# Mamba-2 heads: running sums A spread over partitions by DMA from a DRAM scratch, causal mask moved into the scores

## The chip, the cores and the metric

The kernel runs on one core of a Trainium2 chip. The metric is the device time of one execution in microseconds (us), as a median over runs. A trace shows one profiled execution: for each engine (PE = TensorE matmul, PEld = its weight load, DVE = VectorE, ACT = ScalarE, POOL = GpSimd, SP = SyncE, which here issues most DMAs) when each instruction ran. An engine's name with a q (SPq, ACTq) is its sequencer, where DMAs are issued.

## The reference

One inference step of one layer: a projection `w_in`, an HGRN2 branch and a Mamba-2 (SSD) branch beside each other, their gated sum through `w_out`, a layer norm, a mixture of 32 experts (top 4), and a second layer norm. There are 256 prompt tokens and 8 samples of 4 tokens, 288 columns in all. The change lies in the SSD branch, for its 32 heads of 64 channels in 4 groups (8 heads share B and C):

```python
acum = jnp.cumsum(dtc * a, axis=1)                       # A: running sum over the tokens, one row per head
seg = jnp.exp(jnp.where(causal, acum[:, :, None] - acum[:, None], -jnp.inf))
cb = jnp.einsum('btgn,bsgn->btsg', cc, bc)
w = cb[..., None] * seg * dtc[:, None]
y_intra = jnp.einsum('btsgr,bsgrp->btgrp', w, xc)
```

For every head, a matrix of weights W[s, t] = scores[s, t] x exp(A[t] - A[s]) for t >= s (a sample's tokens see only that sample) is multiplied with x. A falls with t, because `a` is negative, so A[t] - A[s] is at most 0 where t >= s, and positive in the part that the mask cuts away.

## The kernel before

Each engine has one program written out by hand, and semaphores order them. In the second block, PE works through the SSD branch, and between its pieces it does filler projections: products of `w_in` chunks with the transposed inputs (`project(i)`, 16 matmul instructions, and `rows_of`, by whole or half rows). Until filler 34 all of these use one PSUM bank, number 7, so `project(i)` waits (`bank_free`, line 1769) until ACT has copied filler i-1 (`evacuate`, line 1005).

Ahead of the stage in question lies a loop over the 8 sample states (`for b in range(NB)`). GpSimd decays each state (line 936), DVE adds the update (1350), SP stores it (777), PE transposes it and reads it out, and ACT copies the transposed state (1065) and evacuates two fillers. At b = 7, ACT also does HGRN's last exponentials (1081 to 1084).

Then comes the stage of the 16 pairs of heads (PE from line 1890). Source tokens s lie on the 128 partitions; the columns of a head's matrix are 32 for the samples, 128 for prompt tokens t in the second half against s in the second half, and 256 for all prompt t against s in the first half, together SC = 416. The running sums are there in two forms: `av`, with s on the partitions, and as rows by head, `ats`. Each head needs its row of A on all partitions:

- DVE splits `ats` into three bf16 parts, stacked on 96 partitions as `ax` (lines 1335 to 1343).
- PE spreads head n's row over all partitions with a bf16 matmul against a selecting column `m3` (line 1900), and adds the mask `neg` (0 or -1e30) with another one through the identity (line 1901). Each head has one of PSUM banks 0 to 3.
- ACT takes three exponentials per head out of PSUM, with -A[s] as the bias (`nav`, lines 1097 to 1099), into one of 6 buffers `wbuf`.
- DVE multiplies `wbuf` with the scores `cbm` of the group (line 1399).
- PE multiplies the pair's weights with x dt (lines 1911 to 1916). The 32 sample columns also carry an identity on partitions 32 to 63, which adds the part from the old states.
- DVE adds the skip term (`ysk`, 1406) and gates it (`ynT`, 1409); ACT squares it (1111); DVE sums the squares of a group (1417); PE adds these over the partitions (`squares_of`).

In iteration i, PE spreads pair i, multiplies pair i-2 and does a filler: `project(20 + i)` for i < 8, then half rows of `rows_of` for i = 8 to 17. ACT's iteration i has pair i's exponentials first, then a square, and the filler's evacuation last. `then_inc` and `wait_ge` on `r_ab`, `r_e`, `r_W`, `r_y`, `r_yc` and `r_z` tie the engines together. Behind the loop, PE transposes HGRN's keys and goes on with the HGRN branch.

The experts come last. SP loads their weights through a ring of 9 buffers (`piece`, line 818): the first two pieces once HGRN's outputs are transposed (`h_nc`), the others once PE has freed a buffer (`m_f`).

Of the kernel before, what the change touches and what calls it, by code (L numbers as in the profile page):

```python
# [28 lines left out]
HH = 8  # L29
# [60 lines left out]
def build(nc, x_prompt, x_sample, state_hgrn, state_ssm, state_conv, hg_lower_bounds, w_in, hg_norm_w, hg_proj,  # L90
# [10 lines left out]
    def S(name):  # L101
        return ctx.enter_context(nc.semaphore(name))
# [12 lines left out]
    with ctx:  # L115
# [349 lines left out]
        part = at("part", 152.25, [32, T], BF16)  # L465
        ax = at("ax", 206.5, [96, SC], BF16)
        identb = at("identb", 187.25, [P, P], BF16)
        m3 = at("m3", 187.5, [96, SH], BF16)
        eA = at("eA", 187.625, [P, HPG])
        neg = at("neg", 102, [P, T], BF16)  # L470
        dsk = at("dsk", 103.25, [P, XT_])
        WB = 6
        wbuf = [at(f"wbuf{i}", 41.5 + 1.625 * i, [P, SC]) for i in range(WB)]
# [21 lines left out]
        qs = at("qs", 51.25, [P, HH, 32])  # L495
# [44 lines left out]
        q_cz = S("score_padding_cleared")  # L540
# [3 lines left out]
        q_neg = S("causal_mask_ready")  # L544
# [9 lines left out]
        r_wz = S("head_weights_cleared")  # L554
        r_hp = S("final_state_ready")
        r_hc = S("final_state_copied")
        r_a3 = S("A_parts_ready")
        r_ab = S("head_A_spread")
# [193 lines left out]
        with nc.Block() as block:  # L752
# [159 lines left out]
            def _(pool):  # L912
                g = nc.gpsimd
                pstep.on(pool)
                pstep(g.memset(cbm[:, :, 0:32], 0.0))
                g.tensor_copy(cbm[32:64, :, 0:32], ident[32:64, 32:64].unsqueeze(1).broadcast_to([32, SG, 32])).then_inc(q_cz, 1)
                pool.wait_ge(q_cz, 1)
# [5 lines left out]
                pstep(g.tensor_copy(identb[:], ident[:]))  # L923
# [3 lines left out]
                pstep(g.memset(neg[:], 0.0))  # L927
                for cols in (slice(32, T - P), slice(T - P, T)):
                    pstep(g.tensor_scalar(neg[:, cols], tri[:], -1.0, 1e30, ALU.add, ALU.mult))
                g.tensor_scalar(neg[0:32, 0:32], smask[:], -1.0, 1e30, ALU.add, ALU.mult).then_inc(q_neg, 1)  # L930
# [8 lines left out]
                pool.wait_ge(q_h[1], 64)  # L939
                pool.wait_ge(q_h[2], 64)  # L940
                for w in wbuf:
                    g.memset(w[:, 0:32], 1.0).then_inc(r_wz, 1)
# [58 lines left out]
            def _(act):  # L1001
# [34 lines left out]
                a.copy(ats[:], ps[0:32, 5, 0:T])  # L1036
# [4 lines left out]
                act.wait_ge(q_cz, 1)  # L1041
# [4 lines left out]
                for i in range(2, 4):  # L1046
                    evacuate(i)
                for j in range(3):
# [37 lines left out]
                act.wait_ge(r_wz, WB)  # L1086
                act.wait_ge(q_h[0], 64)
                act.wait_ge(q_h[1], 64)
                for i in range(NPAIR + 3):
                    if i < NPAIR:  # L1090
                        if i >= WB // 2:

                            act.wait_ge(r_y, i - WB // 2 + 1)
# [188 lines left out]
            def _(dve):  # L1282
# [14 lines left out]
                for q in range(SG):  # L1297
                    v.tensor_copy(sm4[32 * q:32 * q + 32, :], smask[:])
                    v.tensor_copy(bs2[32 * q:32 * q + 32, :], bsel[:])
                for i in range(3):  # L1300
                    last = v.tensor_copy(m3[32 * i:32 * i + 32, :], ident[0:32, 0:SH])
# [33 lines left out]
                for i in range(3):  # L1335

# [1009 lines left out]
```

## Time and profile before

| | us |
|---|---|
| median of 3 runs (lowest to highest) | 1577.08 (1576.64 to 1578.52) |
| the profiled execution's own time | 1575.55 |
| its span in the trace | 1573.6 |
| PE busy in the span | 1498.5 |
| DVE, ACT, POOL busy | 471.6, 281.0, 108.9 |

The span is what lies between the first and the last instruction of the trace; the time also has what is around it. A busy PE is not yet a PE at its peak, since matmuls are pipelined. The chain of waits follows the work that ended last back from the end, at each step to what released it. In the timeline a row is a run of like instructions: start, duration, engine, line, operation, result <- inputs, shapes, count, and in brackets how long the engine had been idle and what ended that. The granted clock (PEclk) is the share of TensorE's full speed of 2.4 GHz; 0.50 is 1.2 GHz.

### The profile page before, as it was taken

The numbers are of one execution on the slowest core, as the hardware profiler recorded it, in microseconds if no ns is written. First come the engines' busy times: TensorE is split into PE (matmuls) and PEld (weight loads), VectorE is DVE, ScalarE is ACT, GpSimd is POOL, SyncE is SP. The second block draws the span as 40 slices with busy tenths as digits, with TensorE's granted clock in tenths as the row PEclk, the third lists the DMA queues.
The fourth block names the chain that finished last, engine by engine and source line by source line (L and its number), as shares of the span: only waits on it lengthen the run. The fifth ranks groups of instructions, "written<-read, shape, count | busy, mean of one in ns | idle before, by whom it ended". The sixth has DMA issues, their size and how long they took to land.

```text
span 1573.6 us, 21055 instructions
## 1 busy us (share of the span) xinstructions
PE 1498.5 (95%) x8291; PEld 763.3 (49%) x8291; DVE 471.6 (30%) x915; ACT 281.0 (18%) x649; POOL 108.9 (7%) x105
## 2 busy tenths in 40 slices
PE   9999999999998999899999999999899899998896
PEld 7777777655676775333333333333333333333332
DVE  2652554457350026311221122121121121121123
ACT  1222435532120003201010010100100100100102
POOL 1001221001050602000000000000000000000000
PEclk9999999999999999999999999999999999999999
DMA  6345485317238854999999999999999999999994
GB/s 204 107 157 172 153 249 188 107 59 231 87 120 253 293 218 176 382 429 427 428 428 425 429 428 427 426 428 426 429 426 428 428 427 429 424 429 427 427 427 198
DMA packets 102894, 501.83 MB, mean 319 GB/s; under 512 B 7223, under 2 KB 43615, under 8 KB 78079
## 3 DMA queue, kind: packets, MB, share of 16 engines
q1 hardware_dynamic: 100938, 499.37, 79.4%
q8 instruction: 77, 1.26, 0.3%
q10 hardware_dynamic: 1864, 1.08, 0.3%
q14 instruction: 15, 0.12, 0.0%
HBM read 484.76 MB, written 15.67 MB: 318 GB/s over the span
## 4 chain that ended last, share of the span: by engine, by line
PE 65%; DMA 19%; DVE 5%; issue 2%; ACT 1%; DVEq 0%; SPq 0%; ACTq 0%
PE ps L2281 20%; DMA wGU<-in_w_gu 18%; PE ps L2286 11%; PE ps L1786 11%; PE ps L1799 3%; PE ps L2099 3%; PE ps L2239 2%; PE ps L2113 2%; PE ps L2126 2%; PE ps L2220 1%; DVE up L1687 1%; DVE up L1689 1%; DVE act_values L1690 1%; DMA ringS<-in_ssd_proj 1%; PE ps L1862 1%
## 5 line engine op out<-in xcount | busy, mean ns | idle before, releaser
L2281 PE MATMUL ps<-wGU,xe 128*64 128x512 f32 x2048 | 459.5, 601 | 35.0 <-DMA wGU<-in_w_gu 23.0
L2281 PEld LDWEIGHTS ps<-wGU,xe 128*64 128x64 f32 x2048 | 146.0, 138 | 331.0 <-issue 281.4
L2286 PE MATMUL ps<-wD,aT 128*64 128x512 f32 x1024 | 226.8, 595 | 6.3 <-ACT aT L1255 6.3
L1786 PE MATMUL ps<-xT,ring 128*128 128x288 f32 x704 | 179.5, 410 | 2.3 <-PEq L199 2.1
L1786 PEld LDWEIGHTS ps<-xT,ring 128*128 128x128 f32 x704 | 130.7, 190 | 41.3 <-issue 4.3
L2286 PEld LDWEIGHTS ps<-wD,aT 128*64 128x64 f32 x1024 | 70.6, 137 | 140.4 <-issue 128.0
L1687 DVE TENSOR_SCALAR up<-ps 128x512 f32<-128x512 f32 x32 | 22.1, 692 | 384.4 <-PE ps L2261 384.4
L1249 ACT ACTIVATE sg<-ps 128x512 f32<-128x512 f32 x32 | 19.1, 598 | 543.9 <-PE ps L2261 543.9
L1693 DVE COPY ysb<-ps 64x512 f32<-64x512 f32 x32 | 22.2, 694 | 282.3 <-PE ps L2290 282.3
L391 PE MATMUL ps<-xT,ring 128*128 128x288 f32 x320 | 78.1, 407 | 0.0
L2099 PE MATMUL ps<-ynT,ringS 128*128 128x288 f32 x256 | 65.1, 418 | 4.7 <-issue 4.2
L391 PEld LDWEIGHTS ps<-xT,ring 128*128 128x128 f32 x320 | 60.6, 190 | 17.1 <-issue 0.5
L2099 PEld LDWEIGHTS ps<-ynT,ringS 128*128 128x128 f32 x256 | 50.1, 196 | 19.7 <-issue 4.7
L2239 PE MATMUL ps<-ysb,gT 128*128 128x512 f32 x128 | 59.4, 606 | 0.0
L1799 PE MATMUL ps<-ring,xT 128*128 128x512 f32 x128 | 58.2, 600 | 0.0
L1260 ACT COPY ysb<-ps 64x512 f32<-64x512 f32 x32 | 18.5, 578 | 221.1 <-PE ps L2290 221.1
L1670 DVE TENSOR_TENSOR yacc<-yacc,ps 128x512 f32<-128x512 f32 x60 | 41.3, 689 | 25.9 <-PE ps L2239 25.9
L2205 PE MATMUL ps<-hp,psel 128*64 128x512 bf16 x396 | 48.6, 379 | 0.2 <-DVE hp L1649 0.2
L2239 PEld LDWEIGHTS ps<-ysb,gT 128*128 128x128 f32 x128 | 22.9, 189 | 35.1 <-issue 35.1
L1799 PEld LDWEIGHTS ps<-ring,xT 128*128 128x128 f32 x128 | 23.4, 190 | 25.8 <-issue 25.3
L936 POOL TENSOR_TENSOR hst<-hst,dec 128x2048 f32<-128x2048 f32 x8 | 29.1, 3642 | 89.3 <-PE ps L1862 89.3
L2205 PEld LDWEIGHTS ps<-hp,psel 128*64 128x64 bf16 x396 | 23.1, 109 | 19.7 <-DVE hp L1649 0.4
(483 smaller groups left out, 1391.6 us busy)
## 6 DMA issues: line engine op xcount, KB each, us to landing
wGU<-in_w_gu SPq DMA_DIRECT2D x128, 2048.0 KB, 36.2
wD<-in_w_down SPq DMA_DIRECT2D x64, 2048.0 KB, 36.2
ring<-in_w_in SPq DMA_DIRECT2D x21, 2048.0 KB, 9.0
out<-hst SPq DMA_DIRECT2D x8, 1024.0 KB, 5.9
ringS<-in_ssd_proj SPq DMA_DIRECT2D x4, 2048.0 KB, 13.2
out<-Sb SPq DMA_DIRECT2D x2, 2048.0 KB
ring<-in_hg_proj SPq DMA_DIRECT2D x2, 2048.0 KB, 8.5
ring<-in_w_out SPq DMA_DIRECT2D x2, 2048.0 KB, 8.4
```

The costliest lines, as they stand in the source:

```text
L391: last = m.matmul(ps[:, 4 + mt, 0:T], ring[n][:, k, mt * P:(mt + 1) * P], xT[:, k, :], start=(k == 0), stop=(k == KD - 1))
L1670: v.tensor_tensor(y, y, p, ALU.add).then_inc(m_sa, 1)
L1687: dstep(v.tensor_scalar(up[:], ps[:, B_U, :], LIMIT + 1.0, 1.0 - LIMIT, ALU.min, ALU.max))
L1786: last = m.matmul(ps[:, b, 0:T], ring[c % 2][:, k, n * P:(n + 1) * P], xT[:, k, :], start=(k == 0), stop=(k == KD - 1))
L1799: last = m.matmul(ps[:, b, :], xT[:, k, t0:t0 + rows], ring[c % 2][:, k, :], start=(k == 0), stop=(k == KD - 1))
L2099: last = m.matmul(ps[:, 7 - c % 2, 0:T], ringS[n % 2][:, k, (c % 2) * P:(c % 2) * P + P], ynT[:, k, :], start=(k == 0), stop=(k == XT_ - 1))
L2113: last = m.matmul(ps[:, 4 + c % 2, 0:T], ring[n][:, k, (c % 4) * P:(c % 4) * P + P], onT[:, k, :], start=(k == 0), stop=(k == HH - 1))
L2126: last = m.matmul(ps[:, b, :], mT[:, k, t0:t0 + rows], ring[n][:, k, :], start=(k == 0), stop=(k == KD - 1))
L2205: last = m.matmul(ps[half[h], B_X, :], psel[:, t, :], hp0[t][:, i, CW * h:CW * h + CW], start=False, stop=(t == 1 and i == 2))
L2239: return m.matmul(ps[:, bank, :], gT[:, t * P:(t + 1) * P], ysb[j % 2][:], start=True, stop=True)
L2281: last = m.matmul(ps[half[h], bank, :], xe[:, f, hx, :], wgu[n][:, k, col + CW * h:col + CW * h + CW], start=(i == 0 and k == 0), stop=False)
L2286: last = m.matmul(ps[half[h], B_Y, :], aT[:, k, i - 4, :], wdn[n][:, k, CW * h:CW * h + CW], start=(i == 4 and k == 0), stop=False)
```

## The change

A no longer goes over PE. ACT writes the rows `ats` to a DRAM scratch, by head and in the order of the columns (three DMAs). Later, a DMA for each pair reads its two rows of 384 columns back, repeated for all 128 partitions, straight into one of 4 buffers `wbuf` (`spread(k)`, on ACT's queue); one DMA more fetches the sample columns of all heads, repeated for 32 partitions, into `ws`.

The mask is multiplied into the scores once, by GpSimd, instead of being added to the exponents. So that the exponentials of what is masked can't overflow, DVE first limits A[t] to A[s] with a minimum (`bound(k)`, two passes per pair; for the samples one minimum and one subtraction for all heads). ACT takes four exponentials per pair, from SBUF, with -A[s] as the bias, and one for all sample columns. DVE multiplies a pair's weights with the scores in one pass of 768 columns, and the samples' in four passes at the start.

On PE the bf16 matmuls go, and with them DVE's splits, `ax`, `m3`, `neg` and `identb`, and GpSimd's clearing of buffers. GpSimd copies the identity into `ws` behind the last state's decay. PE's y matmuls keep their sizes. ACT issues the sample DMA and those of pairs 0 and 1 at b = 7 of the state loop, behind waits for the stores of states 5 and 6 (whose buffers they overwrite), and that of pair i+2 behind pair i's exponentials, from i = 2 on behind a wait for y(i-2).

```diff
 # ACT, before the state loop
-                a.copy(ats[:], ps[0:32, 5, 0:T])
+                a.copy(ats[:], ps[0:32, 5, 0:T]).then_inc(r_aw, 1)
...
+                act.wait_ge(r_aw, 1)
+                act.dma_start(rows_p[:, 0:P], ats[:, P:2 * P]).then_inc(r_aw, 16)
+                act.dma_start(rows_p[:, P:3 * P], ats[:, 0:2 * P]).then_inc(r_aw, 16)
+                act.dma_start(rows_s, ats[:, 2 * P:T]).then_inc(r_aw, 16)
...
+                def spread(k):
+                    act.dma_start(wbuf[k % WB][:].rearrange("p r t -> p (r t)"), row(rows_p[2 * k:2 * k + 2, :].rearrange("r t -> (r t)"))).then_inc(r_ap[k % 2], 16)
...
+                    if b == NB - 1:
+                        act.wait_ge(r_aw, 1 + 48)
+                        act.wait_ge(q_h[1], 64)
+                        act.wait_ge(q_h[2], 64)
+                        act.dma_start(ws[0:32].rearrange("p h t -> p (h t)"), rows_s.rearrange("h t -> (h t)").partition_broadcast(32)).then_inc(r_aw, 16)
+                        spread(0)
+                        spread(1)
                     evacuate(I_Z + 2 * b + 1)
 # ACT, the stage
                 act.wait_ge(q_h[0], 64)
-                act.wait_ge(q_h[1], 64)
+                act.wait_ge(r_se, 1)
+                a.activation(ws[0:32], ws[0:32], ACT.Exp).then_inc(r_e, 1)
                 for i in range(NPAIR + 3):
                     if i < NPAIR:
-                        for n in (2 * i, 2 * i + 1):
-                            act.wait_ge(r_ab, n + 1)
-                            w, e = wbuf[n % WB], ps[:, n % 4, :]
-                            a.activation(w[:, T - P:SC], e[:, T - P:SC], ACT.Exp, bias=nav[:, 0, n:n + 1])
-                            a.activation(w[:, 32:T - P], e[:, 32:T - P], ACT.Exp, bias=nav[:, 1, n:n + 1])
-                            a.activation(w[0:32, 0:32], e[0:32, 0:32], ACT.Exp, bias=nav[0:32, 2, n:n + 1]).then_inc(r_e, 1)
+                        act.wait_ge(r_se, i + 2)
+                        for r in range(2):
+                            n, w = 2 * i + r, wbuf[i % WB][:, r, :]
+                            a.activation(w[:, P:3 * P], w[:, P:3 * P], ACT.Exp, bias=nav[:, 0, n:n + 1])
+                            last = a.activation(w[:, 0:P], w[:, 0:P], ACT.Exp, bias=nav[:, 1, n:n + 1])
+                        last.then_inc(r_e, 1)
+                        if i + 2 < NPAIR:
+                            if i == 1:
+                                act.wait_ge(r_in, NB)
+                            if i >= 2:
+                                act.wait_ge(r_y, i - 1)
+                            spread(i + 2)
 # DVE, the stage
+                dve.wait_ge(r_aw, 1 + 64)
+                own = av[0:32, 2, :].unsqueeze(2).broadcast_to([32, SH, 32])
+                dstep(v.tensor_tensor(ws[0:32], ws[0:32], own, ALU.min))
+                v.tensor_tensor(ws[0:32], ws[0:32], own, ALU.subtract).then_inc(r_se, 1)
+                def bound(k):
+                    dve.wait_ge(r_ap[k % 2], 16 * (k // 2 + 1))
+                    for t, at_ in ((0, P), (1, 0)):
+                        w = wbuf[k % WB][:, :, at_:at_ + P]
+                        last = v.tensor_tensor(w, w, av[:, t, 2 * k:2 * k + 2].unsqueeze(2).broadcast_to([P, 2, P]), ALU.min)
+                    last.then_inc(r_se, 1)
+                bound(0)
+                dve.wait_ge(q_neg, SG + 2)
+                dve.wait_ge(r_e, 1)
+                for q in range(SG):
+                    part = ws[0:32, HPG * q:HPG * q + HPG, :]
+                    last = v.tensor_tensor(part, part, cbm[0:32, q, 0:32].unsqueeze(1).broadcast_to([32, HPG, 32]), ALU.mult)
+                last.then_inc(r_W, 1)
                 for i in range(NPAIR + 5):
                     if i < NPAIR:
-                        for n in (2 * i, 2 * i + 1):
-                            dve.wait_ge(r_e, n + 1)
-                            w = wbuf[n % WB]
-                            v.tensor_tensor(w[:], w[:], cbm[:, n // HPG, :], ALU.mult).then_inc(r_W, 1)
+                        if i + 1 < NPAIR:
+                            bound(i + 1)
+                        dve.wait_ge(r_e, i + 2)
+                        w = wbuf[i % WB][:]
+                        v.tensor_tensor(w, w, cbm[:, i // 4, 32:SC].unsqueeze(1).broadcast_to([P, 2, SC - 32]), ALU.mult).then_inc(r_W, 1)
 # GpSimd
+                pool.wait_ge(q_cm, SG)
+                for q in range(SG):
+                    scores = cbm[:, q, 32:T].rearrange("p (c t) -> p c t", c=2)
+                    g.tensor_tensor(scores, scores, tri[:].unsqueeze(1).broadcast_to([P, 2, P]), ALU.mult).then_inc(q_neg, 1)
+                g.tensor_tensor(cbm[0:32, :, 0:32], cbm[0:32, :, 0:32], smask[:].unsqueeze(1).broadcast_to([32, SG, 32]), ALU.mult).then_inc(q_neg, 1)
...
+                pool.wait_ge(r_dc, NB)
+                g.tensor_copy(ws[32:64], ident[32:64, 32:64].unsqueeze(1).broadcast_to([32, SH, 32])).then_inc(q_neg, 1)
 # PE
-                    if i < NPAIR:
-                        if i >= 2:
-                            pe.wait_ge(r_e, 2 * i - 2)
-                        for n in (2 * i, 2 * i + 1):
-                            m.matmul(ps[:, n % 4, 0:SC], m3[:, n:n + 1].broadcast_to([96, P]), ax[:], start=True, stop=False)
-                            m.matmul(ps[:, n % 4, 0:T], identb[:], neg[:], start=False, stop=True).then_inc(r_ab, 1)
                     k = i - 2
...
-                        pe.wait_ge(r_W, 2 * k + 2)
+                        pe.wait_ge(r_W, k + 2)
```

## Rows read from the trace of the kernel before

**Rows 1.** Page, busy time and share of the span by engine.

```profile
PE 1498.5 (95%) x8291; PEld 763.3 (49%) x8291; DVE 471.6 (30%) x915; ACT 281.0 (18%) x649; POOL 108.9 (7%) x105
```

**Rows 2.** Chain of waits in order of time: start, us, what.

```profile
486.53 4.24 issue
490.77 33.81 PE ps L2099 x128
...
540.56 15.79 PE ps L2099 x64
...
1031.21 36.73 DMA wGU<-in_w_gu
```

**Rows 3.** Timeline at the start of the stage.

```profile
246.78 12.33 SPq L777 DMA_DIRECT2D out<-hst  x2
...
252.35 1.07 ACT L1065 COPY hT<-ps 128x512 f32<-128x512 f32 x2
...
256.42 2.29 DVE L1350 TENSOR_TENSOR hst<-hst,ps 128x2048 f32<-128x2048 f32 x1 [7.86 <-POOL hst L936]
...
258.82 0.10 PEld L1900 LDWEIGHTS ps<-ax,m 96*128 96x128 bf16 x1 [0.89 <-issue]
...
258.91 2.79 DVE L1387 TENSOR_TENSOR xdt<-ps,eA 32x512 f32<-32x512 f32 x4 [0.20 <-PE ps L1879]
...
262.18 0.29 ACT L1084 ACTIVATE dl<-dl 128x128 f32<-128x128 f32 x1
...
264.36 4.15 PE L1786 MATMUL ps<-xT,ring 128*128 128x288 f32 x16 [0.25 <-ACT qT L1014]
...
268.34 0.34 PE L1900 MATMUL ps<-ax,m 96*128 96x416 bf16 x1
...
269.04 0.30 PE L1912 MATMUL ps<-wbuf,xdt 64*64 64x32 f32 x4
```

**Rows 4.** Timeline, first y matmuls of pairs 1, 12, 13 and 14.

```profile
274.76 0.30 PE L1912 MATMUL ps<-wbuf,xdt 64*64 64x32 f32 x4
...
334.52 0.30 PE L1912 MATMUL ps<-wbuf,xdt 64*64 64x32 f32 x4
...
339.80 0.30 PE L1912 MATMUL ps<-wbuf,xdt 64*64 64x32 f32 x4
...
344.46 0.30 PE L1912 MATMUL ps<-wbuf,xdt 64*64 64x32 f32 x4
```

**Rows 5.** Lines 1399, 1097 (ns least/median/most, starts) and a timeline row of 1126.

```profile
L1399 DVE TENSOR_TENSOR wbuf<-wbuf,cbm x32: 584/593/594, 263.8 to 341.5; 128x416 f32<-128x416 f32 x32
L1097 ACT ACTIVATE wbuf<-ps,nav x32: 449/453/481, 262.4 to 340.6; 128x256 f32<-128x256 f32 x32
362.33 1.17 ACT L1126 ACTIVATE cbm<-cbm 128x1152 f32<-128x1152 f32 x1
```

**Rows 6.** DMAs: state stores to landing, lines 896 and 829, one issue.

```profile
out<-hst SPq DMA_DIRECT2D x8, 1024.0 KB, 5.9
DMA to landing us min/median/max: 4.6/4.6/4.6
DMA to landing us min/median/max: 10.3/10.3/10.3
1548.45 0.42 SPq L896 DMA_DIRECT2D lnb<-in_ln_b  x1
```

**Rows 7.** Window behind the gap: us, busy by engine, granted clock, DMA.

```profile
490.70:495.50 4.80, 4.73 (x10) 3.48 (x11) 0.00 (x0) 0.00 (x0) 0.00 (x0) 0.50 1.10 358
```

**Rows 8.** DVE beside GpSimd: line 1409 (ns), and timeline rows.

```profile
L1409 DVE TENSOR_TENSOR ynT<-ynT,ysk x16: 457/457/3431, 271.7 to 351.3; 128x288 f32<-128x288 f32 x16
350.81 3.62 POOL L947 TENSOR_TENSOR xdt<-xdt,dtmp 128x2048 f32<-128x2048 f32 x1 [94.07 <-PE ps L1916]
432.88 3.75 POOL L951 TENSOR_TENSOR vm<-vts,bs 128x1024 f32<-128x1024 f32 x2 [74.65 <-PE ps L2047]
433.49 0.42 DVE L1497 TENSOR_TENSOR ots<-ps,gts 128x256 f32<-128x256 f32 x1 [7.34 <-ACT junk L1165]
```

More of the change, by code:

```diff
@@ L464, in build @@
         ats = at("ats", 151, [32, T])
[L465 to L468, printed above, removed]
+        rows_p = nc.dram_tensor("prompt_A_rows", [SH, SC - 32], F32, kind="Internal").ap()
+        rows_s = nc.dram_tensor("sample_A_rows", [SH, 32], F32, kind="Internal").ap()
         eA = at("eA", 187.625, [P, HPG])
-        neg = at("neg", 102, [P, T], BF16)
         dsk = at("dsk", 103.25, [P, XT_])
-        WB = 6
-        wbuf = [at(f"wbuf{i}", 41.5 + 1.625 * i, [P, SC]) for i in range(WB)]
+        WB = 4
+        wbuf = [at(f"wbuf{i}", kb, [P, 2, SC - 32]) for i, kb in enumerate((41.5, 44.5, 47.5, 81))]
+        ws = at("ws", 52, [64, SH, 32])
         sqa = [at(f"sqa{i}", 88 + 1.125 * i, [P, T]) for i in range(2)]
@@ L494, in build @@
         ufin = at("ufin", 92, [P, HH, P])
-        qs = at("qs", 51.25, [P, HH, 32])
+        qs = at("qs", 50.75, [P, HH, 32])
         U = [at(f"U{i}", kb, [P, 4, 4, P]) for i, kb in enumerate((144, 52.5))]
@@ L543, in build @@
         q_cmk = S("masked_C_ready")
-        q_neg = S("causal_mask_ready")
+        q_neg = S("scores_masked_then_identity_ready")
         r_bm = S("masked_B_ready")
@@ L553, in build @@
         r_w = S("weighted_x_ready")
-        r_wz = S("head_weights_cleared")
         r_hp = S("final_state_ready")
         r_hc = S("final_state_copied")
-        r_a3 = S("A_parts_ready")
-        r_ab = S("head_A_spread")
+        r_aw = S("A_rows_written_then_sample_rows_loaded")
+        r_ap = [S(f"pair_A_rows_loaded{i}") for i in range(2)]
+        r_se = S("exponents_bounded")
         r_e = S("head_decays_ready")
@@ L1298, in _ @@
                     v.tensor_copy(sm4[32 * q:32 * q + 32, :], smask[:])
-                    v.tensor_copy(bs2[32 * q:32 * q + 32, :], bsel[:])
-                for i in range(3):
-                    last = v.tensor_copy(m3[32 * i:32 * i + 32, :], ident[0:32, 0:SH])
+                    last = v.tensor_copy(bs2[32 * q:32 * q + 32, :], bsel[:])
                 dstep(last)
@@ L1334, in _ @@
                 mask(0)
-                for i in range(3):
-                    dstep(v.tensor_copy(part[:], ats[:]))
-                    v.tensor_copy(ax[bands[i], 0:32], part[:, 2 * P:T])
-                    v.tensor_copy(ax[bands[i], 32:T - P], part[:, P:2 * P])
-                    last = v.tensor_copy(ax[bands[i], T - P:SC], part[:, 0:2 * P])
-                    if i < 2:
-                        dstep(v.tensor_tensor(ats[:], ats[:], part[:], ALU.subtract))
-                last.then_inc(r_a3, 1)
                 for b in range(NB):
@@ L1907, in _ @@
                             pe.wait_ge(r_yc, k - 1)
[L1908 removed]
+                        pe.wait_ge(r_W, k + 2)
                         y = ps[:, 4 + k % 2, :]
[L1910 to L1916 removed]
+                        half = [(slice(64 * r, 64 * r + 64), wbuf[k % WB][:, r, :], ws[:, 2 * k + r, :], slice(P * k + 64 * r, P * k + 64 * r + 64)) for r in range(2)]
+                        for p, w, w2, x in half:
+                            m.matmul(y[p, 2 * P:T], xdt[0:64, 2, x], w2, start=True, stop=False)
+                        for p, w, w2, x in half:
+                            m.matmul(y[p, 0:2 * P], xdt[:, 0, x], w[:, P:3 * P], start=False, stop=False)
+                        for p, w, w2, x in half:
+                            last = m.matmul(y[p, P:2 * P], xdt[:, 1, x], w[:, 0:P], start=False, stop=True)
                         last.then_inc(r_y, 1)
@@ L1944, in _ @@
                 pe.wait_ge(h_k, 2)
-                pe.wait_ge(r_e, 2 * NPAIR)
                 for j in range(4):
```

30 lines of the change are left out of this document (1 added, 29 removed).

## Prediction

> **What bounds the kernel now.** I read the page's busy shares first, then the chain of waits, then the timeline of the stretch that the diff touches. PE is busy for 95% of the span [rows 1], so the question is only where PE's order stands on the chain. In the chain [rows 2] the stage of the pairs, which lies between 258.8 and 352 us, is PE from end to end; at 1031 us the chain changes to the expert weights' DMA. What SP loads for the experts is released by events behind this stage (the first pieces wait for the transposed HGRN outputs, later ones for PE's use of a buffer), so I let a shift of the stage's end pass to the end of the kernel one to one; the opposite is a rival below.
>
> I call y(k) the six small matmuls of pair k, starting at line 1912, and project(n) the filler projection in between. In the timeline [rows 3] PE enters the stage at 258.82 us, the second project starts at 264.36 and y(0) at 269.04. Later [rows 4]: y(1) at 274.76, 5.72 behind y(0); y(13) 5.28 behind y(12); and y(14) only 4.66 behind y(13), because no spread of A is left to do in that iteration. This last step is the change in small: the same half row of fillers, the same y, without the four bf16 matmuls.
>
> **Part 1, the bf16 spreads leave PE.** 64 matmuls go (lines 1900 and 1901, two pairs of them in each of 16 iterations). 5.28 - 4.66 = 0.62 us for an iteration [rows 4]. Between y(0) and y(15) there are 13 iterations with a spread (i = 3 to 15): 13 x 0.62 = 8.1 us. Ends: the distance from line 1900's first start of iteration 2 to y(0) is 0.70 [rows 3], so at most 9.1; at least 6.8, if an iteration gives 0.52 because the next weight load loses its cover. The three groups before y(0) count in part 2.
>
> **Part 2, the start of the stage.** PE has one filler bank here, so the second project waits until ACT has copied the first. ACT copies it in iteration 0 behind its exponentials, now as before. What these wait for gets longer:
> - DVE ends its weighting of the inter-chunk part at 258.91 + 2.79 = 261.70 [rows 3]. Then come a minimum and a subtraction of 32x1024. By 0.593 for 416 elements [rows 5] and 2.29 for 2048 [rows 3] an element costs 1.04 ns, so 1.22 each: 264.2.
> - ACT, done with HGRN's exponentials at 262.47 [rows 3], waits for that. Exp of 32x1024: 1.17 for 1152 elements [rows 5], so 1.05: 265.25. Four exponentials of pair 0 (256 and 128 elements, twice) start some 0.3 apart, 0.45 the longest [rows 5]: 1.3, so 266.6. The bound of pair 0 on DVE (two passes of 256, 0.43 each) is done at 265.1 and is hidden.
> - ACT issues the transfer of pair 2: 0.42 for the broadcast at line 896 [rows 6], the nearest in shape; what it takes beyond that delays the next step by as much. The copy of the filler takes another 0.4. So the second project starts at 267.4 instead of 264.36.
>
> PE's first project, no longer behind a spread, runs from 258.87 to 262.9, and then PE stands for 4.5 us. From 267.4 on, the project takes as long as before without the spread: 269.04 - 264.36 - 0.70 = 3.98; y(0) at 271.4, 2.35 late. W(0) isn't later than that: 1.7 for four head-weight products of 32x256, 0.85 for bound(1), 0.96 for the 768-element product, behind the exp at 265.25, give 268.8.
>
> Everything here supposes that the sample rows land before 261.7. ACT is free to issue them at 252.35 + 1.07 = 253.4 [rows 3] if the store of state 6 is in: issued at 246.78 [rows 3] and 5.9 on its way [rows 6], so 252.7. An undisturbed broadcast of 512 KB took 4.6, one that met other loads 10.3 [rows 6]: landing between 258.4 and 264.5 with the issue; the upper end would add 2.5 to the delay, the lower end nothing. I take 4.6, the row in which no big load stood ahead in the queue, as none does here.
>
> **Part 3, the clock.** After a PE gap of 4.24 us the chain has 33.81 us for 128 matmuls of line 2099, and later 15.79 for 64 [rows 2]: 33.81 - 31.58 = 2.2 us more. The windows show why: for 4.8 us behind the gap the granted clock is 0.50, which is 1.2 GHz, while PE is busy [rows 7]. My new gap is as long as the first, so I take 2.2 as its second price; ends 0 and 2.4 (half of that stretch).
>
> **Part 4, what lies beside.** In the loop DVE does per pair a product of 768 (0.96), two bounds (0.43 each) and the old ysk, ynT and sqa: 3.3 us; ACT four exponentials, a square, a copy and a DMA issue, 2.7: both below a period of 4.66. A transfer is issued two pairs ahead. On ACT's queue the issue of transfer i+2 waits for y(i-2), which PE does at the start of the same iteration; behind it stand the square and the filler copy, which isn't due for another 3 us. On DVE bound(i+1) waits for a landing, and behind it stand the product of pair i, due two periods later, and ysk(i-2), due one period later. With 4.6 us none of these is late. At the score copies, ACT's three row stores come where ACT now waits for PE; GpSimd's masking has ten us before its first state. The loss of DVE's splits frees only idle DVE time. I cost all this at nothing; if the cover goes, it is rival 3.
>
> GpSimd now copies 32x1024 while DVE adds state 7. The DVE pass of line 1409, both inputs in SBUF, took 3.43 instead of 0.46 where it met GpSimd's line 947; that of line 1497, one input in PSUM, took 0.42 beside GpSimd's line 951 [rows 8]. The addition reads PSUM, so I add nothing; were it locked out as line 1409 was, state 7 and PE's entry would be later by GpSimd's copy, at most 1.8 (half of line 947's 3.62). [...]
>
> **The sum.** 8.1 - 2.35 - 2.2 = 3.55 us less. Against the profiled execution: span 1573.6 - 3.55 = 1570.05, its time 1575.55 - 3.55 = 1572.0 with the same 1.95 around the span. The median of the runs shown is 1.5 above that execution: 1577.08 - 3.55 = 1573.5.
>
> **Rivals.**
> 1. The start costs less: the clock stays at 2.4 GHz, or ACT's start is quicker by as much. Then 8.1 - 2.35 = 5.75 less: 1571.3. Against it: the only gap of this length was followed by the slow clock.
> 2. The gain is swallowed by the expert stage, whose chain is DMA from 1031 us [rows 2]: if the weight stream starts when it does now, the end doesn't move: 1577.1. For it: that DMA share. Against it: the stream's start is tied to PE's progress, as said.
> 3. Slower: the transfers become the loop. Landing of i, bound 0.85, exponentials 1.3, issue 0.4, then the way of transfer i+2: a period of (L + 2.55)/2 per pair, L being the time to landing. Before, a period is 5.72 or 5.28 [rows 4], 5.4 in the mean of the 15 from y(0) to y(15); with 4.55 lost at the start the turning point is a period of 5.1, L = 7.65. The undisturbed row says 4.6; the disturbed one 10.3 [rows 6], which would be a period of 6.4, 15 x 1.0 + 4.55 = 20 us more and 1597. Three loads of w_in fall into the stage, and not every pair meets one, so a mixture with L around 8.5 is more to be feared: a period of 5.5, 15 x 0.1 + 4.55 = 6 us more, 1583. [...]
>
> **How the numbers follow.** The likeliest, 0.50: 1573.5, by its own ends (9.1 - 2.35 at best, 6.8 - 4.85 - 2.4 at worst) between 1570.3 and 1577.5. Rival 1: 0.25. Rival 2: 0.10. Rival 3: 0.15. The range 1570.3 to 1579 holds the first three cases and leaves out most of rival 3 and the tail of rival 1. A change under 0.2%, 3.15 us, can't be told from none here. Faster by more than that: all of rival 1 and a little over half of the likeliest, 0.25 + 0.27 = 0.52. Within: the rest of it and rival 2, 0.33. Slower: rival 3, 0.15.
>
> **What would show it.** In the new trace: y(k) to y(k+1) 5.1 us beside whole projects and 4.66 beside half rows; PE's gap of some 4.5 us before the second project, ended by ACT's copy, and a granted clock of 0.5 behind it; the transfers to wbuf landing in 4 to 6 us; y(0) some 4.5 us later than now, y(15) some 3.5 earlier, and the same distance at the end. The prediction is wrong where PE waits for DVE's products inside the loop, where the gap is under 3 us, or where y(15) moves and the end doesn't.

## The result, and the profile after

| | before | after |
|---|---|---|
| median of the timed runs | 1576.86 us (1576.5 to 1578.52, 4 runs) | 1565.28 us (1563.51 to 1567.27, 4 runs) |
| span of the profiled execution | 1573.6 us | 1564.1 us |

The ratio is 0.9926, with a 95% interval from 0.9913 to 0.9938: some 11.6 us less, where the prediction said 3.55 less and a range down to 1570.3. In the runs made for the experiments the kernel before had medians of 1575.73 to 1576.01 us (8 to 11 runs each), which makes it 10.5 to 10.7 less. The page after, its span, busy times (the line of before is [rows 1]) and the queue on which engines fetch their code (packets, MB, share):

```profile
span 1564.1 us, 20898 instructions
...
PE 1486.2 (95%) x8226; PEld 757.5 (48%) x8227; DVE 476.1 (30%) x920; ACT 278.8 (18%) x618; POOL 110.6 (7%) x98
...
q8 instruction: 37, 0.61, 0.2%
```

and that queue in the page of before:

```profile
q8 instruction: 77, 1.26, 0.3%
```

The changed stage came out as forecast. The first y matmuls over all pairs (least/median/most ns, first and last start), before and then after:

```profile
L1912 PE MATMUL ps<-wbuf,xdt x64: 219/230/241, 269.0 to 349.7; 64*64 64x32 f32 x64
```

```profile
L1921 PE MATMUL ps<-ws,xdt x64: 219/230/240, 273.3 to 345.9; 64*64 64x32 f32 x64
```

From y(0) to y(15) it was 80.7 us and is 72.6: 8.1 less. From the last inter-chunk matmul, just ahead of the stage (started at 258.2 before and 257.8 after), to y(15) it was 91.5 and is 88.1: 3.4 less. Its start, in the timeline after (start, length, engine, what; in brackets the idle time before it and what ended it), which answers to [rows 3]:

```profile
258.37 4.12 PE L1804 MATMUL ps<-xT,ring 128*128 128x288 f32 x16
...
262.54 1.21 DVE L1394 TENSOR_TENSOR ws<-ws,av 32x1024 f32<-32x1024 f32 x1
...
263.84 1.06 ACT L1095 ACTIVATE ws<-ws 32x1024 f32<-32x1024 f32 x1 [1.80 <-DVE ws L1394]
...
266.19 0.37 ACT L1007 COPY qT<-ps 128x288 f32<-128x288 f32 x1
...
266.61 6.71 PE L1804 MATMUL ps<-xT,ring 128*128 128x288 f32 x16 [4.12 <-ACT qT L1007]
...
273.25 0.30 PE L1921 MATMUL ps<-ws,xdt 64*64 64x32 f32 x4
...
278.37 0.30 PE L1921 MATMUL ps<-ws,xdt 64*64 64x32 f32 x4
```

TensorE stands still for 4.12 us until ACT has copied the first filler behind its exponentials, and the second project then takes 6.71 instead of 4.15 us [rows 3]. The window behind the gap has the clock at 0.50:

```profile
266.60:270.00 3.40, 3.39 (x7) 2.53 (x8) 1.36 (x3) 1.49 (x4) 0.00 (x0) 0.50 1.05 395
```

The rest of the gain lies where nothing was changed, in the loop over the experts. Its gate-and-up matmuls, before (first and last start, and for what TensorE waited in front of them: us, times):

```profile
L2281 PE MATMUL ps<-wGU,xe x2048: 590/592/1112, 641.1 to 1545.5; 128*64 128x512 f32 x187
...
  DMA wGU<-in_w_gu: 23.0, 19
  issue: 12.0, 6
```

and after:

```profile
L2289 PE MATMUL ps<-wGU,xe x2048: 590/592/644, 638.7 to 1535.9; 128*64 128x512 f32 x187
...
  DMA wGU<-in_w_gu: 33.0, 29
  issue: 0.7, 1
```

From the first to the last of them it was 904.4 us and is 897.2. Five pauses that wait for nothing the profile shows ("issue") have gone. The first stands in the chain of waits of before at the end of the loop's first turn (start, us, what):

```profile
830.29 2.19 issue
832.48 15.65 PE ps L2281 x64
```

At the same place the chain after goes on without one, and its group of 64 takes 13.74:

```profile
827.92 13.74 PE ps L2289 x64
```

The longer group of before is the clock again, in its windows (us, busy by engine, granted clock, DMA):

```profile
834.00:836.00 2.00, 2.00 (x8) 0.59 (x6) 0.00 (x0) 0.00 (x0) 0.00 (x0) 0.50 0.97 410
836.00:838.00 2.00, 2.00 (x8) 0.55 (x6) 0.00 (x0) 0.00 (x0) 0.00 (x0) 0.70 1.02 426
```

The trace of before has fetches of code in every turn of the loop, nine in each of the middle ones; the trace after has none behind the first turn. Each of the five pauses lies beside a fetch: it begins 0.7 to 0.8 us after one has started and ends 3.0 us after that start (the first has its fetch at 829.48 and ends at 832.48).

The pauses are what meets the eye, but the loop's length follows the weights. Time from issue to landing of the 89th load of expert weights, before and then after:

```profile
wD<-in_w_down SPq DMA_DIRECT2D x1, 2048.0 KB, 33.9
```

```profile
wD<-in_w_down SPq DMA_DIRECT2D x1, 2048.0 KB, 39.7
```

Counted from the experts' first matmul, two pauses and the slow clock behind them had this load issued 8.3 us later before than after (at 1009.51 and 998.83 us of the traces), and it landed only 2.6 us later: the loads stand in a queue that is full, and one lands every 4.9 us. The 41st lands 164.6 us behind the first matmul before and 164.9 after, the 192nd and last 911.1 and 903.9. That is the 7.2 us. Before, it is lost in five steps, loads that land 6.4 to 6.6 us behind the one ahead of them (at 831.6, 999.4, 1143.0, 1296.1 and 1449.5 us), each 1.9 to 2.6 us after a fetch of code has started. The last three stand 30, 54 and 79 us ahead of TensorE's next pause, so the pause did not cause them. How a fetch holds up the weights, and why only five of the 40 fetches that went do, no run shows.

### The profile page after: what moved, and what is told of

It is laid out like the page before. It is cut to its first block, busy times and chain, and to the rows that moved or that the text cites. A ratio compares the mean times of both kernels' runs of the same rounds, so it can differ in the third digit from the quotient of the medians.

```text
span 1564.1 us, 20898 instructions
## 1 busy us (share of the span) xinstructions
PE 1486.2 (95%) x8226; PEld 757.5 (48%) x8227; DVE 476.1 (30%) x920; ACT 278.8 (18%) x618; POOL 110.6 (7%) x98
## 4 chain that ended last, share of the span: by engine, by line
PE 59%; DMA 26%; DVE 4%; ACT 1%; issue 1%; DVEq 0%; SPq 0%; ACTq 0%
DMA wGU<-in_w_gu 25%; PE ps L2289 15%; PE ps L1804 11%; PE ps L2294 10%; PE ps L1817 4%; PE ps L2107 3%; PE ps L2121 2%; PE ps L2134 2%; PE ps L2247 1%; PE ps L2228 1%; DMA ringS<-in_ssd_proj 1%; DVE up L1705 1%; DVE up L1707 1%; DVE act_values L1708 1%; PE ps L1880 1%
## 5 line engine op out<-in xcount | busy, mean ns | idle before, releaser
L2289 PE MATMUL ps<-wGU,xe 128*64 128x512 f32 x2048 | 454.7, 594 | 33.7 <-DMA wGU<-in_w_gu 33.0
L1804 PE MATMUL ps<-xT,ring 128*128 128x288 f32 x704 | 183.9, 417 | 6.2 <-ACT qT L1007 4.1
L391 PE MATMUL ps<-xT,ring 128*128 128x288 f32 x320 | 78.1, 407 | 0.0
L1350 DVE TENSOR_TENSOR hst<-hst,ps 128x2048 f32<-128x2048 f32 x8 | 18.3, 2287 | 50.8 <-POOL hst L930 50.8
## 6 DMA issues: line engine op xcount, KB each, us to landing
wbuf<-prompt_A_rows ACTq DMA_DIRECT2D x16, 384.0 KB, 4.0
```

Source lines behind the costliest of these rows:

```text
L391: last = m.matmul(ps[:, 4 + mt, 0:T], ring[n][:, k, mt * P:(mt + 1) * P], xT[:, k, :], start=(k == 0), stop=(k == KD - 1))
L1804: last = m.matmul(ps[:, b, 0:T], ring[c % 2][:, k, n * P:(n + 1) * P], xT[:, k, :], start=(k == 0), stop=(k == KD - 1))
L2289: last = m.matmul(ps[half[h], bank, :], xe[:, f, hx, :], wgu[n][:, k, col + CW * h:col + CW * h + CW], start=(i == 0 and k == 0), stop=False)
```

## The experiments

Theory 1: the 64 matmuls that went took their code with them, so the loop over the experts starts at another place within a packet of code, and fits where it didn't. Theory 2: the experts run faster since their weights or their stage start earlier. Theory 3: all of the gain is the changed stage's. A turn of the loop is 1670 instructions in TensorE's trace; a packet is 1.26 MB / 77 = 16.4 KB, and where code runs straight on, consecutive fetches are 252, 254 and 256 instructions apart.

**The place of the loop, in the kernel before.** The loop header alone is changed:

```diff
-                with pe.Fori(0, TURNS) as it:
+                with nc.Fori(0, TURNS, engines=[pe.engine], head_slot={pe.engine: 32}) as it:
```

> The kernel before, with one thing set: TensorE's loop over the experts (1670 instructions of 64 bytes in its trace) is loaded so that its first instruction is the 32nd of a 16 KB packet of code. Read from the instruction fetches of the two traces it begins at about the 160th in the kernel before and at about the 33rd after the change, so that it lies over 8 packets before and over 7 after. Nothing of the changed stage is touched. Theory 1 (most of the gain is this place of the loop, which the removal of 64 matmuls from the code ahead of it shifted): the fetches of code on queue q8 fall from 77 to 37 or 38, none after 820 us; the pauses of 2.2 us at each turn and the half clock behind them go; 1568 to 1570 us, 7 to 9 us less than before. Theory 2 (the experts are faster after the change because their weights start earlier or because less work lies ahead) and theory 3 (the gain comes from the changed stage alone): 1576 to 1578 us, as before, whatever the fetches do.

1568.91 us (1567.47 to 1569.37, 5 runs), ratio to before 0.9952 (0.9939 to 0.9966): 6.9 less, 38 fetches. The rows of its matmuls:

```profile
L2281 PE MATMUL ps<-wGU,xe x2048: 590/592/644, 641.5 to 1538.8; 128*64 128x512 f32 x187
...
  DMA wGU<-in_w_gu: 33.0, 29
  issue: 0.7, 1
```

897.3 us from first to last, as after the change, though the stage of the pairs is the old one. The last load of weights lands 904.0 us behind the first matmul. Theories 2 and 3 fall.

**The mirror, in the kernel after.** The same line with `head_slot={pe.engine: 160}`.

> The mirror of it: the kernel after the change, with the first instruction of TensorE's loop over the experts set to the 160th of a packet of code, where it lay before. Theory 1: code is fetched again in every turn (75 to 80 packets), the pauses of some 2.2 us come back at 4 or 5 turns with the granted clock at 0.50 behind each, and of the change only its stage is left: 1572.5 to 1574.5 us. Theories 2 and 3: 1565 to 1566 us, as after.

1570.94 us (1569.96 to 1575.61, 7 runs), ratio 0.9972 (0.996 to 0.9983), 77 fetches, and

```profile
L2289 PE MATMUL ps<-wGU,xe x2048: 590/592/1061, 635.8 to 1540.8; 128*64 128x512 f32 x187
...
  DMA wGU<-in_w_gu: 26.1, 25
  issue: 11.4, 6
```

905.0 us: the pauses are back, and the last load lands at 911.6. The time is 1.6 below the range given; in its profiled run the experts start 2.9 us earlier than in the kernel after, of which 1.7 are there before the stage begins (last inter-chunk matmul at 256.1 instead of 257.8). Between these two kernels nothing differs up to there: in the 13 profiles of this study that point lies anywhere from 255.7 to 259.3. It is a scatter that every single time here carries.

**A hint.** The kernel before, its loop where it was:

```diff
-                with pe.Fori(0, TURNS) as it:
+                with nc.Fori(0, TURNS, engines=[pe.engine], hint_back_edge=True) as it:
```

> [...] Theory 1 in a narrower form, that the price is the pause in which the branch waits for its first packet of code: the fetches stay at 70 or more, the pauses shrink below 1 us, the clock holds, and the time is within 2 us of the first kernel of this group (1568 to 1571). If the price lies in the fetches themselves or in the packets behind the first: 1574 to 1578 us. Theories 2 and 3: as before, 1576 to 1578.

1570.34 us (1567.89 to 1570.51, 5 runs), ratio 0.9959 (0.9946 to 0.9973); experts 897.2 us. The time is as expected of theory 1, but not by the way expected: the fetches didn't stay, they fell to 38, and the pauses at the turns' ends went with them. In its profile there is no fetch from 802 us to 1551, behind the last turn, so not of the packet behind the loop either; I read this as the eight packets of the loop staying once no ninth pushes in; no other run tests that reading.

**Two sizes.** The kernel after, `head_slot` 111 and 128, one timed execution each.

> A size: the kernel after, TensorE's loop over the experts loaded so that it begins at instruction 111 of a packet of 256. The loop is 1670 instructions; 111 + 1670 = 1781 lies within 7 packets (1792). Theory 1 (the loop stays in TensorE's instruction memory as long as its packets and the one fetched ahead are no more than 8): 37 or 38 fetches, none after 820 us, no pauses at the turns, first expert matmul to last 897 us as in the kernel after. A rival, that what counts is the place of the code ahead of the loop or how far the loop was moved: pauses in some turns, 904 us.

> The same, beginning at instruction 128, 17 places further: 128 + 1670 = 1798 needs an eighth packet by 6 instructions. Theory 1: nine fetches in every turn again, 75 to 80 in all, pauses of 2.1 us with the half clock behind, 904 to 905 us from the first expert matmul to the last. If the cost grew with how far the loop reaches into the next packet instead, almost nothing would be seen here: 897 to 898 us.

At 111 (1563.99 us, experts 897.1):

```profile
q8 instruction: 38, 0.62, 0.2%
...
L2289 PE MATMUL ps<-wGU,xe 128*64 128x512 f32 x2048 | 454.6, 594 | 33.6 <-DMA wGU<-in_w_gu 32.9
```

At 128 (1577.99 us, experts 904.2):

```profile
q8 instruction: 67, 1.10, 0.3%
...
L2289 PE MATMUL ps<-wGU,xe 128*64 128x512 f32 x2048 | 456.3, 596 | 38.6 <-DMA wGU<-in_w_gu 30.2
```

The columns of the second line are busy time, ns of one, idle time before. It is a step: 17 instructions further, six of them in an eighth packet, cost about as much as the 160 of the mirror, which has 38 there (904.2 and 905.0 us). The time of this single run also has 1.86 us of a pause at its end and the latest start of all (259.3), so its total is not read further.

The expectation of 75 to 80 fetches, nine in every turn, failed at 128. Two of the five turns' ends, near 1175 and 1530 us, pass without a fetch (none from 1145.0 to 1346.7 us) and without a pause. What TensorE waited for in front of its gate-and-up matmuls there:

```profile
  DMA wGU<-in_w_gu: 30.2, 28
  issue: 8.4, 4
```

One of the four is the 0.72 us in front of the first matmul. So three pauses came instead of five, and the loop is as long as with five: the last load of weights lands 910.9 us behind the first matmul, again after five late ones, of which that at 1147.2 us follows a fetch at 1145.0 and has no pause within 140 us. The length goes with the late loads and not with the number of pauses.

**Code that runs straight.** After the change TensorE also has a pause ahead of the experts, in the small score matmuls of the other heads (timeline after):

```profile
354.09 1.27 PE L1965 MATMUL ps<-qT,kT 128*32 128x32 f32 x123
357.39 0.23 PE L1965 MATMUL ps<-qT,kT 128*32 128x32 f32 x3 [2.03 <-issue]
```

A fetch of code starts at 354.70 us, 0.66 ahead of the pause, and the pause ends 2.69 behind that start. In the kernel before, whose copy of these starts some 130 instructions later in the program, there is none. The next kernel is the first one of these experiments (before, its loop at 32) with this line ahead of the transposes that stand before them (it places the code that follows within its packet):

```diff
+                pe.addr_align(256, offset=218, max_nops=0)
```

> Does the place of code cost in straight code too? After the change TensorE stands idle for 2.03 us at 355.4 us inside the 144 small score matmuls of the other head type, which issue 288 instructions in 1.3 us; a packet of code begins 10 instructions into them there, and 140 in the kernel before, where no idle time is seen. This is the kernel before with the loop placed as in the first kernel of the runs above (1568.91 us) and these matmuls moved to where they lie after the change. Theory (a whole packet of small matmuls is used up before the next has come): 2.0 us idle before about the 124th of them, and 2 to 3 us more than 1568.9, some 1571 to 1572. Rival (the idle time has to do with the transfers of the changed stage): no idle time there, 1568.5 to 1569.5.

The pause came (timeline of this kernel):

```profile
355.47 1.27 PE L1958 MATMUL ps<-qT,kT 128*32 128x32 f32 x122
359.09 0.23 PE L1958 MATMUL ps<-qT,kT 128*32 128x32 f32 x3 [2.35 <-issue]
```

with a fetch started at 356.41, 2.68 us ahead of its end; but the time didn't: 1568.63 us (1566.63 to 1571.46, 5 runs), the same as 1568.91, where 1571 to 1572 was expected. The next wait takes up most of it: TensorE's pause ahead of the second head projection, [rows 2]'s 4.24, is 3.88 us here and 5.29 without the score pause. So theory and rival were each right in half: the place of the code makes the pause, and the pause costs no time in this kernel.

**The start of the stage.** The kernel after, ACT's copy moved:

```diff
+                evacuate(I_Q)
                 act.wait_ge(q_h[0], 64)
                 act.wait_ge(r_se, 1)
 ...
-                    if i < 8:
+                    if 0 < i < 8:
                         evacuate(I_Q + i)
```

> The kernel after, with ScalarE's first copy out of the PSUM bank of the filler projections put ahead of the exponentials instead of behind them. After the change TensorE stands idle for 4.12 us at 262.5 us and runs its next projection at the half clock (6.71 instead of 4.1 us). If that idle time is ScalarE's order and nothing else, the second projection starts at about 263.2, runs in 4.1 us, and the first y matmuls start when the masked weights of the first pair are there (their product ends at 267.96 in the trace after): about 268.2 instead of 273.25, and if the shift reaches the end one to one, 1560 to 1561.5 us. If the stream of expert weights, which fills the DMA engines from 660 us on, takes the gain, 1564 to 1565.5 us, with the experts' first matmul earlier and their last one not.

1559.72 us (1558.95 to 1561.72, 4 runs), ratio 0.9899 (0.9884 to 0.9914): 5.6 less than after. Its timeline:

```profile
256.24 4.12 PE L1805 MATMUL ps<-xT,ring 128*128 128x288 f32 x16
...
260.39 0.40 ACT L1007 COPY qT<-ps 128x288 f32<-128x288 f32 x1 [0.49 <-PE ps L1805]
...
260.84 4.15 PE L1805 MATMUL ps<-xT,ring 128*128 128x288 f32 x16 [0.49 <-ACT qT L1007]
...
265.97 0.30 PE L1922 MATMUL ps<-ws,xdt 64*64 64x32 f32 x4 [0.98 <-DVE wbuf L1418]
```

The project takes 4.15 us behind a gap of 0.49, and 6.71 behind one of 4.12. From the first project to y(0) it is 9.73 us instead of 14.88, 5.15 less. That is the gap of 4.12 and the 2.56 of the slow project, less the waits of 0.49 and 0.98 that stand there now. At the experts' first matmul 4.4 are there (376.5 us behind the last inter-chunk matmul instead of 380.9), and the kernel's median is 5.6 less, 0.3 below the range given. The experts take 897.2 us as in the kernel after: their stream of weights does not swallow the gain.

**Transfers with one pair of lead.** The kernel after; one timed execution.

```diff
-                        spread(1)
 ...
-                        if i + 2 < NPAIR:
+                        if i + 1 < NPAIR:
 ...
-                            if i >= 2:
-                                act.wait_ge(r_y, i - 1)
-                            spread(i + 2)
+                            if i >= 3:
+                                act.wait_ge(r_y, i - 2)
+                            spread(i + 1)
```

> The third rival of the prediction, at its price: the kernel after with each pair's spread transfer issued one pair ahead instead of two (only the first is issued before the loop). If the transfers' latency is what the lead hides, each pair must now pass issue 0.33, landing 4.0, bounds 0.75 and exponentials 1.8 one behind the other, 6.9 us at most and 5.1 at least (if the issue doesn't wait for the exponentials to end), against the 5.12 and 4.67 us between the y matmuls now: TensorE idle before y in most pairs, 3 to 28 us more than 1564 to 1565.3, the likelier end 10 to 15. If the transfers land much earlier than they seem to, or the filler projections cover one pair as well: no idle time, 1564 to 1567 us.

1571.98 us; from the last inter-chunk matmul to the experts it takes 387.3 us instead of 380.9, so 6.4 more: inside the broad range, under the 10 to 15 that I thought likelier. And the place was wrong. No y waits but the first (0.56); what waits are three of the four sums of squares (each over a group of four pairs), 5.6 us together in its timeline, where none of them waits with two pairs of lead:

```profile
306.96 0.75 PE L1905 MATMUL ps<-sqa,ones 128*128 128x288 f32 x2 [1.96 <-DVE sqa L1434]
...
328.90 0.96 PE L1905 MATMUL ps<-sqa,ones 128*128 128x288 f32 x2 [2.71 <-DVE sqa L1434]
...
349.05 0.72 PE L1905 MATMUL ps<-sqa,ones 128*128 128x288 f32 x2 [0.89 <-DVE sqa L1434]
```

DVE waits in order for each landing (34.7 us in 13 waits; 16.2 in 6 with two pairs of lead), and the squares stand behind that wait in its queue.

**DVE's cover.** The kernel after, the minimum taken twice; one timed execution.

```diff
+                        if k >= 2:
+                            dstep(v.tensor_tensor(w, w, av[:, t, 2 * k:2 * k + 2].unsqueeze(2).broadcast_to([P, 2, P]), ALU.min))
                         last = v.tensor_tensor(w, w, av[:, t, 2 * k:2 * k + 2].unsqueeze(2).broadcast_to([P, 2, P]), ALU.min)
```

> How much cover the new work on VectorE has: the kernel after with each pair's bound taken twice from the third pair on (the second minimum changes no value), 0.75 us more and a wait between them in each of 14 pairs. VectorE is busy 3.3 of 5.12 us in the first half of the loop and 3.6 of 4.64 in the second (traces of the kernel after). If the prediction was right that this work lies wholly beside TensorE: y matmuls at the same distances, no idle time of TensorE, 1564 to 1566 us. If the bounds are already close to the path (they come between transfer and exponentials): 0.8 us a pair, 11 us more.

1566.51 us, half a microsecond above the range. All y keep their distance but one, behind the only new wait, again at the squares:

```profile
326.59 0.72 PE L1908 MATMUL ps<-sqa,ones 128*128 128x288 f32 x2 [1.39 <-DVE sqa L1437]
```

The experts start 380.7 us behind the last inter-chunk matmul (380.9 after). The cover holds for about this much and hardly more.

**Versions that beat both.** First the copy, the loop at 32, and the score matmuls moved within their packet (`addr_align` with offset 100 ahead of the filler in front of them).

> All three together on the kernel after: ScalarE's first copy ahead of the exponentials (1559.72 us alone), the loop over the experts at instruction 32 of a packet, and the code moved so that the 144 small score matmuls begin at about the 116th instruction of one. Theory: the 2.04 us idle time at 348.1 us and the half clock behind it (5.07 instead of 3.60 us for the 8 matmuls that follow, 1.02 instead of 0.75 for the sums before them) go, 3.7 us: 1555.5 to 1557 us. Rival (the idle time only moves to the next place of waiting, the transfer of the head projection's weights at 479 us, which ends a wait of 3.99 us there): 1559 to 1560 us.

1559.17 us (1558.37 to 1560.08, 4 runs), ratio 0.9892 (0.9876 to 0.9909). The range given is missed, and the rival's 1559 to 1560 met: the score pause only fell from 2.04 to 1.06 us, the pause ahead of the second head projection is 4.14 where it was 3.99, and against 1559.72 without these moves the runs show no difference. The experts do start 2.6 us earlier, counted from the last inter-chunk matmul (373.9 for 376.5), so it may be small and covered by the scatter; that stays open. Then, on top of it, SyncE's state writes moved:

```diff
-                sp.wait_ge(h_sa, 4)
-                for half in range(2):
-                    sp.dma_start(hg_rows(o_hg_s, half), Sb[half][:] ...).then_inc(s_out, 16)
 ...
                 ssd_weights(0)
+                sp.wait_ge(h_sa, 4)
+                for half in range(2):
+                    sp.dma_start(hg_rows(o_hg_s, half), Sb[half][:] ...).then_inc(s_out, 16)
                 ssd_weights(1)
```

> Does a gain ahead of the experts reach the end? The last version (1559.17 us: copy first, both pieces of code placed) with SyncE's write of two 2 MB states moved behind the first load of the second head projection's weights. TensorE waits there for 4.14 us (479.5 to 483.65), the load is issued behind those writes and takes 13 us to land, where its like take 8.5 to 9. If the writes are what delays it, that wait shrinks to less than 1 us and the half clock behind it goes: experts 4 us earlier, 1554 to 1556 us. If the load itself takes its time whatever stands ahead of it, or the writes now delay the second load: 1558 to 1560 us.

1551.69 us (1551.51 to 1553.38, 5 runs), ratio 0.9847 (0.9833 to 0.986), better than the range. TensorE now goes from the filler into the head projection:

```profile
469.71 7.44 PE L1804 MATMUL ps<-xT,ring 128*128 128x288 f32 x30
476.98 3.32 PE L2108 MATMUL ps<-ynT,ringS 128*128 128x288 f32 x13
```

The four loads of its weights land in 9.6 us in the median, against 12.7 in the version before and 13.0 after the change. The pause of 4.14 us is gone, and from there to the next projection it is 62.4 instead of 64.2 us, as the slow clock of [rows 7] went with it: the experts start 368.1 us behind the last inter-chunk matmul, 5.8 less than in the version before. The medians differ by 7.5; the rest is not traced to the move, and its profiled run reached the last inter-chunk matmul 2.4 us earlier by the scatter named above.

## Why the prediction was wrong

Two distances, in the profiled run of each kernel (starts from the rows by line; the last inter-chunk matmul is line 1879 of before):

| kernel | last inter-chunk matmul to the experts' first | experts' first to last |
|---|---|---|
| before | 382.9 | 904.4 |
| before, loop at 32 / hint / score matmuls moved | 384.0 / 384.2 / 383.4 | 897.3 / 897.2 / 897.3 |
| after | 380.9 | 897.2 |
| after, loop at 160 / 111 / 128 | 379.7 / 379.2 / 381.1 | 905.0 / 897.1 / 904.2 |

The first column is the change itself: four kernels with the old stage have 383.6 in the mean, four with the new one 380.2, which is 3.4 less (single profiled runs, that lie within 1.3 and 1.9 of each other). The prediction's sum was 3.55. With the 7.2 of the second column it makes 10.6.

- *Part 1, 8.1.* Measured 8.1 from y(0) to y(15); y(1) 5.12 behind y(0).
- *Part 2, a gap of 4.5 and y(0) 2.35 late.* The sample rows had landed in time: DVE went on to them at 261.29 without a wait. The gap was 4.12, and the second project began 0.8 earlier than I had it (266.61 for 267.4). 0.45 of this lies ahead of the stage (first project at 258.37; its like in [rows 3] at 258.82); the rest is about the issue of the transfer, which went out at 264.47, ahead of pair 0's exponentials and not between them and the copy.
- *Part 4, nothing for what lies beside.* Right: no y waits inside the loop. The transfers landed in 4.0 us in the median, and a second minimum per pair still found room. GpSimd's copy (1.03 us, from 256.08) ran beside DVE's addition and didn't lock it out (2.29 us, as before).
- *The failed step: "so I let a shift of the stage's end pass to the end of the kernel one to one".* It takes the loop over the experts to last as long as before, a term put at nothing without a reason: what the prediction argued for was the start of the stream alone. The shift did pass, but 7.2 us went besides, out of a stage that no line of the diff touches. The sum counted what 64 matmuls take to run, and not that they are 128 instructions ahead of a loop. 160 + 1670 instructions lie over 8 packets of 256, 33 + 1670 over 7; with eight, the trace of before has nine fetches in each of the middle turns, a pause of 2.2 to 2.3 us at each of the five turns' ends, and behind four of these a granted clock of 0.50 for 3.4 us. By TensorE's own account the gate-and-up matmuls have 11.3 us less of pauses and 4.8 less of busy time (459.5 to 454.7) against 10.0 more of waiting for weights. But that is how the time is filled, and not what sets it: the loop ends with its weights, whose last load landed 7.2 us earlier, and the same 7 us came with three pauses as with five. The place of the loop is shown to be the cause, by moving the loop alone both ways; that the fetches held up the weights is read from the landings.
- *Rival 2 (the experts swallow the gain)* had its premise right, that the weights set the pace of the experts, and not what follows: the stream started with the stage's end, as the prediction held against it (41st load 164.6 and 164.9 us behind the first matmul). And rival 1 didn't come: it had nothing for the clock, which cost 2.6. Rival 3 has its price from the run with one pair of lead: 6.4 us, through the sums of squares and not through y.

How much of the loop stays with TensorE, as I read it from the fetches: seven packets and one fetched ahead stay (37 to 39 fetches in all after the change, at 32 and at 111, none of them in a turn behind the first), eight and one don't (77 before and at 160, and 67 at 128, where two of five turns' ends passed without a fetch), and with the hint, without the one ahead, eight stay (38). In straight code a fetch can cost as well: in the 288 instructions of small score matmuls that issue in 1.3 us, the trace after has a pause of 2.03 us.

## What to carry to other kernels

A change of instruction count ahead of a large loop can be a change of the loop, as the 128 instructions here, with 7.2 us in it: count its instructions and look where it starts and how many packets it spans before pricing anything by its run time alone, and pin the place when two kernels are to be compared. A pause on the engine that sets the end can cost twice, once by itself and once by the clock behind it (4.12 us and 2.6 here, and nothing behind one of 0.49). Where something else sets the pace, as the weights do in the loop over the experts, a pause that catches the eye need not be the price: look at what the stage ends with, here the landing of its last load. Where a queue is served in order, the wait for a late transfer is paid by what stands behind it, here the squares (5.6 us in three waits).

## What was not expected of the hardware

- The cost of the loop's place is a step: starting at instruction 111, 38 packets of code and 897.1 us for the experts; at 128, 67 packets and 904.2.
- The 7 us come with late loads of weights and not with TensorE's pauses: three pauses at 128, five at 160, and 904.2 and 905.0 us; the last load lands 910.9 and 911.6 us behind the first matmul, and 903.6 to 904.0 in the kernels without such fetches but for the first turn's.
- A hint at the head of the loop takes the fetches away too (77 to 38), not only the wait for them.
- Straight code can starve TensorE: 2.03 us ahead of the 124th of 144 small matmuls that elsewhere issue their 288 instructions in 1.3 us. Whether such a pause costs depends on the next wait, which took it up in the one kernel where it was put in by itself.
- Two writes of 2 MB ahead of a 2 MB load on the same queue: with the writes moved behind it, the loads land in 9.6 instead of 12.7 us, and the experts start 5.8 us earlier.
